# Seven block products for the mixer's output projection, and weight differences formed in the input projection

**Profiler page.** One profiled execution on the slowest core, in us unless ns is written; L12 is line 12 of the kernel. 1 busy time (PEld: TensorE's weight loads), 2 busy tenths in 40 slices (PEclk: granted clock), 3 DMA queues, 4 the chain that ended last, 5 costly groups with the idle time before them and its releaser, 6 DMA issues. The chain is left out here.

```text
span 1817.8 us, 27740 instructions
## 1 busy us (share of the span) xinstructions
PE 1751.4 (96%) x10342; PEld 1602.9 (88%) x10342; DVE 1141.0 (63%) x1354; ACT 782.3 (43%) x1489; POOL 767.2 (42%) x644
## 2 busy tenths in 40 slices
PE   6999999999989999999999989999999999999998
PEld 5999999988867788898788879999999999988887
DVE  6325765765666632413536288888888888677874
ACT  5126773325566432312143255444444444443441
POOL 4001212014444272212127428766666666448642
PEclk9999999998989999999999999999999999999999
DMA  6222111224245263124516722222222222397753
GB/s 169 80 56 62 42 36 49 84 85 122 60 135 191 94 234 121 47 105 145 192 68 210 254 67 73 72 72 72 72 72 72 72 72 72 136 377 236 243 190 121
DMA packets 173569, 215.06 MB, mean 118 GB/s; under 512 B 14695, under 2 KB 122600, under 8 KB 171648
## 3 DMA queue, kind: packets, MB, share of 16 engines
q1 hardware_dynamic: 172560, 213.55, 36.0%
q0 software_dynamic: 896, 0.19, 0.1%
q10 hardware_dynamic: 16, 0.00, 0.0%
HBM read 167.11 MB, written 46.60 MB: 118 GB/s over the span
## 5 line engine op out<-in xcount | busy, mean ns | idle before, releaser
L3901 PE MATMUL ffn_banks<-h_parts,up_hi 128*128 128x384 f32 x1920 | 488.7, 335 | 7.6 <-DVE h_parts L4397 4.5
L3901 PEld LDWEIGHTS ffn_banks<-h_parts,up_hi 128*128 128x128 f32 x1920 | 345.7, 188 | 9.7 <-issue 7.8
L3901 PE MATMUL ffn_banks<-h_parts,up_lo 128*128 128x384 f32 x960 | 320.7, 334 | 0.0
L4287 POOL TENSOR_TENSOR up_lo<-up_raw,up_hi 128x512 fp32r<-128x512 f32 x172 | 258.5, 1518 | 105.2 <-ACT up_hi L4056 74.5
L1000 PE MATMUL proj_banks<-x_hi,in_w_hi 128*128 128x384 f32 x624 | 212.6, 341 | 0.5 <-DVE x_lo L251 0.5
L1000 PE MATMUL proj_banks<-x_hi,in_w_lo 128*128 128x384 f32 x624 | 208.7, 334 | 0.0
L1000 PE MATMUL proj_banks<-x_lo,in_w_hi 128*128 128x384 f32 x624 | 208.6, 334 | 0.0
L3901 PEld LDWEIGHTS ffn_banks<-h_parts,up_lo 128*128 128x128 f32 x960 | 180.2, 188 | 0.0
L4337 POOL TENSOR_TENSOR h_parts<-down_cells,h_parts 128x512 fp32r<-128x512 f32 x69 | 103.2, 1499 | 90.4 <-ACT h_parts L4125 90.3
L4012 PE MATMUL ffn_banks<-h_parts,up_hi 128*128 128x512 f32 x352 | 137.1, 390 | 0.0
L4015 PE MATMUL ffn_banks<-h_parts,up_lo 128*128 128x512 f32 x352 | 137.0, 389 | 0.0
(11 more groups left out here) (574 smaller groups left out, 3803.4 us busy)
## 6 DMA issues: line engine op xcount, KB each, us to landing
up_raw<-in_w_up SPq DMA_DIRECT2D x44, 512.0 KB, 3.9
up_raw<-ffn_gated_rows SPq DMA_DIRECT2D x44, 320.0 KB, 5.8
ffn_gated_rows<-h SPq DMA_DIRECT2D x22, 576.0 KB, 2.8
in_w_raw<-in_w_in SPq DMA_DIRECT2D x24, 512.0 KB, 4.0
down_cells<-down_sums SPq DMA_DIRECT2D x44, 256.0 KB, 4.1
up_raw<-ffn_gated_rows SPq DMA_DIRECT2D x33, 256.0 KB, 3.5
down_sums_cells<-in_w_down SPq DMA_DIRECT2D x7, 1024.0 KB, 6.5
down_sums<-down_sums_cells SPq DMA_DIRECT2D x7, 1024.0 KB
```

The lines of the kernel that those rows point to most:

```text
L3901: ins = nc.tensor.matmul(banks[:, bank, 0:TC], wt[:, j, k, :], parts[:, q, x, k, :], start=(fresh and n == 1), stop=(n == last), skip_grou ...
L4287: nc.gpsimd.tensor_tensor(w_lo[:, j], weights.full(j), w_hi[:, j].bitcast(F32), ALU.subtract).then_inc(weights.split[j], 1)
```

**Timings so far.**

| what | value |
|---|---|
| median of 3 runs | 1819.88 us (1819.06 to 1823.27) |
| the profiled execution: its time, its span | 1819.15 us, 1817.8 us |
| TensorE matmul busy | 1751.4 us (96%) |
| VectorE / ScalarE / GpSimd busy | 1141.0 / 782.3 / 767.2 us |
| mean granted TensorE clock | 0.992 |
| `wo` stage, first product to last addition into h | 629.7 to 731.9 us |

**Reference program.**

```python
h = x + jnp.concatenate([out_a, out_b, out_c], axis=-1) @ lw['w_o']     # (1152 x 1024) @ (1024 x 1024)
...
h = h + memory_attend(rmsnorm(h, lw['norm_mem_g']), mem_k, mem_v, lw)   # ends in @ lw['w_mo']
...
h = h + (jax.nn.silu(ug) * uv) @ lw['w_down']                           # (1152 x 2816) @ (2816 x 1024)
```

**Patch.** The `wo` projection becomes `block_projection`. Tiles 0 to 3 are the near rows, tiles 4 to 7 the far rows, tile 8 is the odd tile. With the activations cut into near/far rows and first/second half of the features (A11, A12, A21, A22) and the weights into W11, W12, W21, W22, the passes in order are

```diff
-class DownSums:
-    STEPS = NF // 2
+class WeightSums:
+    SLOTS = 4
+    DOWN = NF // 2
+    STEPS = DOWN + KD // 2
+    AT_TILE = {6: (0, 1), 7: (2, 3, 4), 8: (5, 6, 7), 9: (8, 9), 10: (10, 11, 12), 11: (13, 14)}
+    AFTER_PAD = {1: range(0, 3), 2: range(3, 9), 3: range(9, 15)}
...
+    def load(self, sp, m):
+        if m >= self.SLOTS:
+            sp.wait_ge(self.stored[m % self.SLOTS], 16 * (m // self.SLOTS))
+        sp.dma_start(self.cells[m % self.SLOTS], self.rows[m]).then_inc(self.landed[m % self.SLOTS], 16)
+
+    def form(self, pool, m):
+        b, done = self.cells[m % self.SLOTS], self.FORMED[m]
+        pool.wait_ge(self.landed[m % self.SLOTS], 16 * (m // self.SLOTS + 1))
+        self.nc.gpsimd.tensor_tensor(b[:, 0, 1], b[:, 0, 1], b[:, 0, 0], ALU.subtract).then_inc(self.formed, 1)
...
+    def store_and_load(self, sp, m):
+        sp.wait_ge(self.formed, self.FORMED[m + 1])
+        sp.dma_start(self.kept[m], self.cells[m % self.SLOTS]).then_inc(self.stored[m % self.SLOTS], 16)
+        if self.SLOTS <= m + self.SLOTS - 1 < self.STEPS:
+            self.load(sp, m + self.SLOTS - 1)
...
 in_projection:
@@ sync, at column tile n
+                for m in C.weight_sums.AT_TILE.get(n, ()):
+                    C.weight_sums.store_and_load(sp, m)
@@ scalar
             def silu(m):
+                if m == 0:
+                    C.weight_sums.wait_stored(act, (0, 1))
...
             def square(r):
+                else:
+                    C.weight_sums.wait_stored(act, (2, 3))
@@ gpsimd, after the padding of buffer number pad
+                for m in C.weight_sums.AFTER_PAD.get(pad, ()):
+                    C.weight_sums.form(pool, m)
...
+def block_projection(nc, C, tag, actT, near, far, odd, weights, sums_at, out, sums, residual, squares, stored, stored_too,
+                     then):
...
+        @block.vector
+        def _(dve):
...
+            for k in range(HK):
+                low_a(P_Q1, k)
+                if k < BY_VECTOR:
+                    dve.wait_ge(b_high, k + 1)
+                    nc.vector.tensor_tensor(b_lo[:, at(P_Q1, k), :], b_cell(P_Q1, k), b_hi[:, at(P_Q1, k), :].bitcast(F32),
+                                            ALU.subtract).then_inc(b_split_first, 1)
+            for k in range(HK):
+                low_a(P_Q2, k)
+            dve.wait_ge(stored_too, 32)
+            for k in range(HK):
+                nc.vector.tensor_tensor(s1[:, k, :], actT[:, k, far_at], actT[:, HK + k, far_at], ALU.add).then_inc(s1_formed, 1)
+            for j in range(TILES + 1):
+                take(P_Q1, j)
+            for n in (P_Q2, P_Q5, P_Q6):
+                for j in range(TILES):
+                    low_a(n + 1, j)
+                    if n == P_Q2:
+                        dve.wait_ge(s1_formed, j + 1)
+                        nc.vector.tensor_tensor(s2[:, j, :], s1[:, j, :], actT[:, j, near_at], ALU.subtract).then_inc(s2_formed, 1)
...
+                    take(n, j)
+                take(n, TILES)
...
 row_projection:
-            for k in by_vector:
-                beside.form(dve, nc.vector, k)
```

More of the change, by code:

```diff
@@ L423 @@
     RING = NormParts.RING
-    ORDER = (0, 3, 1, 4, 5, 6, 7, 2)
-    FREE_AT = {0: 12, 1: 14, 2: 16}
+    ORDER = (3, 4, 5, 6, 7, 2, 0, 1)
     def __init__(self, nc, C, ph, tag, src, gain_col, hi, lo, rows, weights):
@@ L442, in first_weights, with wait_low_free @@
         pass
-    def wait_low_free(self, dve, k, projected):
-        if k == 0:
+    def wait_low_free(self, dve, k, done):
+        if k == self.ORDER[0]:
             dve.wait_ge(self.C.keys_stored, 16)
[L447 to L456, removed]
+        if k < 2:
+            dve.wait_ge(done, self.LOW_FREE_AT)
     def turn(self, pe, i):
@@ L513, in first_weights @@
     def first_weights(self, act):
-        self.C.down_sums.wait_stored(act, DownSums.STEPS)
         for part, pair in enumerate(((A11, A12), (A21, A22))):
@@ L709, in in_projection @@
         w_hi, w_lo, high, split = weights.hi, weights.lo, weights.high, weights.split
+        C.weight_sums.open(ph)
         R = M["blocks"]
@@ L801, in _ @@
                     sp.wait_ge(norm.turned, NP * KD)
+                    for m in range(C.weight_sums.SLOTS):
+                        C.weight_sums.load(sp, m)
                     for t in range(2):
@@ L1549, in _ @@
         def _(sp):
+            sp.sem_inc(C.semaphores_clear, 1)
             def load_up(e):
@@ L1814, in _ @@
         def _(act):
+            act.wait_ge(C.semaphores_clear, 1)
             def up_exp(e):
@@ L1960, in _ @@
         def _(pool):
+            pool.wait_ge(C.semaphores_clear, 1)
             def masked(g):
@@ L2705, in wait @@
         engine.wait_ge(self.landed[i % self.RING], 16 * (i // self.RING + 1))
-WO_SUMS, MO_SUMS = tuple(range(4)), tuple(range(4, NF // 2))
-class DownSums:
-    STEPS = NF // 2
-    def __init__(self, nc, C, A):
-        self.nc = nc
[L2718 to L2721, removed]
-    def open(self, C):
[L2724 to L2743, removed]
@@ new lines, with __init__, wait_stored @@
+class WeightSums:
[4 more added lines that the diff above has]
+    AFTER_PAD = {1: range(0, 3), 2: range(3, 9), 3: range(9, 15)}
+    def __init__(self, nc, A, cells):
+        self.nc = nc
+        halves = [w.rearrange("(r f p) (c x) -> f p r c x", r=2, p=P, c=2) for w in (A["w_down"][0], A["w_o"][0])]
+        self.rows = [halves[0][k] for k in range(self.DOWN)] + [halves[1][k] for k in range(KD // 2)]
+        self.kept = nc.dram_tensor("weight_sums", (self.STEPS, P, 2, 2, 512), F32, kind="Internal").ap()
+        self.cells = [cells[:, 2048 * i:2048 * i + 2048].rearrange("p (r c x) -> p r c x", r=2, c=2) for i in range(self.SLOTS)]
+        self.FORMED = [3 * min(m, self.DOWN) + 4 * max(m - self.DOWN, 0) for m in range(self.STEPS + 1)]
+    def open(self, C):
+        self.landed = [C.sem(f"sums_landed{i}") for i in range(self.SLOTS)]
+        self.stored = [C.sem(f"sums_stored{i}") for i in range(self.SLOTS)]
+        self.formed = C.sem("sums_formed")
+    def load(self, sp, m):
[6 more added lines that the diff above has]
+        self.nc.gpsimd.tensor_tensor(b[:, 0, 1], b[:, 0, 1], b[:, 0, 0], ALU.subtract).then_inc(self.formed, 1)
+        pool.wait_ge(self.formed, done + 1)
+        self.nc.gpsimd.tensor_tensor(b[:, 1, 1], b[:, 1, 1], b[:, 0, 1], ALU.subtract).then_inc(self.formed, 1)
+        pool.wait_ge(self.formed, done + 2)
+        if m < self.DOWN:
+            self.nc.gpsimd.tensor_tensor(b[:, :, 0], b[:, 1:2, 1].to_broadcast([P, 2, 512]), b[:, :, 0], ALU.subtract
+                                         ).then_inc(self.formed, 1)
+        else:
+            self.nc.gpsimd.tensor_tensor(b[:, 0, 0], b[:, 1, 1], b[:, 0, 0], ALU.subtract).then_inc(self.formed, 1)
+            self.nc.gpsimd.tensor_tensor(b[:, 1, 0], b[:, 1, 0], b[:, 1, 1], ALU.subtract).then_inc(self.formed, 1)
+    def store_and_load(self, sp, m):
[3 more added lines that the diff above has]
+            self.load(sp, m + self.SLOTS - 1)
+    def wait_stored(self, engine, slots):
+        for i in slots:
+            engine.wait_ge(self.stored[i], 16 * len(range(i, self.STEPS, self.SLOTS)))
@@ new lines, with __init__, open, place @@
+P_Q1, P_Q2, P_Q5, P_Q6, P_Q3, P_Q7, P_Q4 = BLOCK_PASSES = tuple(range(7))
+class BlockWeights:
+    RING, HK = 12, KD // 2
+    def __init__(self, C, tag, raw, matrix, kept):
+        self.raw, self.matrix, self.kept = raw, matrix, kept
+        self.landed = [C.sem(f"{tag}_b_landed{i}") for i in range(self.RING // 2)]
+    def open(self, more):
+        self.more = more
+    def place(self, b):
+        return b if b < self.RING else b - self.RING if b < 2 * self.RING else b - 3 * self.RING // 2
+    def before(self, b):
+        return None if b < self.RING else b - self.RING if b < 2 * self.RING else b - self.RING // 2
+    def cell(self, b):
+        i = self.place(b)
+        rows = self.raw if i < 6 else self.more
+        return rows[:, i % 6 // 2, 512 * (i % 2):512 * (i % 2) + 512]
+    def block(self, b):
+        n, k = divmod(b, self.HK)
+        if n in (P_Q1, P_Q2, P_Q3):
+            row, half = {P_Q1: (k, 0), P_Q2: (self.HK + k, 0), P_Q3: (self.HK + k, 1)}[n]
+            return self.matrix[P * row:P * row + P, 512 * half:512 * half + 512]
+        row, half = {P_Q5: (0, 1), P_Q6: (1, 1), P_Q7: (0, 0), P_Q4: (1, 0)}[n]
+        return self.kept[k, :, row, half, :]
+    def load(self, sp, b):
+        sp.dma_start(self.cell(b), self.block(b)).then_inc(self.landed[self.place(b) // 2], 16)
+    def wait(self, engine, b):
+        pair = [x for x in range(b // 2 * 2 + 2) if self.place(x) // 2 == self.place(b) // 2]
+        engine.wait_ge(self.landed[self.place(b) // 2], 16 * len(pair))
@@ L2746, in row_projection @@
 def row_projection(nc, C, tag, actT, n_tiles, weights, out, sums, residual=None, loaded=False, squares=None, stored=None,
-                   stored_too=None, kept=None, then=None, order=None, beside=None, steps=()):
```

(33 more changed lines are left out.)

256 lines of the change are left out of this document (added).

**Effect.** Change in run time: +0.56%.

The changed kernel takes 1829.66 us (median of 7 runs, 1826.45 to 1832.07) against 1819.06 us before (7 runs beside them). The ratio is 1.0056, with a 95% interval of 1.0044 to 1.0069: slower by about 10 us, not faster by 9.

What follows compares the result with a forecast made beforehand. TensorE was taken to bound the changed stage, the mixer's output projection: 1819.9 - 11.0 us of products + 2 us of waits = 1811 us, the weight differences hidden in the input projection; range 1806 to 1817 us.

Steps and rivals of the forecast that it cites:

- The products: Mixer's output projection: 384 products of 512 columns instead of 432; 48 x 0.23 = 11.0 us removed, all on TensorE's path.
- VectorE in the block passes: Output projection through the fourth pass: 38 x 1.0 + 22 x 0.69 = 53 us against about 52 of products; 2 us waits.
- The passage to the next stage: From the mixer's output projection to the query projection: the prediction gave no term or size for it.
- the sum: Whole kernel: 1819.9 - 11.0 of products + 2 of waits = 1811 us.
- The weight differences in the input projection: Input projection: GpSimd's 15 steps, about 75 us, hidden in its waits; last six end near 135 to 142, 8 to spare.
- The collisions of GpSimd and VectorE: Block passes: 128x512 VectorE operation 1.32 us beside GpSimd, estimated 0.7 alone; half of 38 beside it, 1.0 us each.
- The way to the other side: VectorE held by GpSimd delays block passes 12 us, late stores hold ScalarE some 3 us: 1824 us; slower: 0.09.

**Why the prediction was wrong.**

The main cause of the outcome, outright: the weight differences that were moved into the input projection end too late, because the queue refills their four places too late, and ScalarE, through it VectorE and through both TensorE, waits for that chain. With nothing changed but the column tiles at which the queue stores and reloads, the kernel took 1819.3 us instead of 1829.7 (ratios to before 1.0002, interval 0.9991 to 1.0014, and 1.0056, interval 1.0044 to 1.0069), and the last product of the input projection started at 399.9 us instead of 413.7 (398.2 before). That is the loss; of the gain that was forecast little came even so, since with the block products alone the kernel was 3.5 us faster and not 9.

Point by point:

- The products. The prediction counted 48 products less, at 0.23 us each, 11.0 us. The stage from first to last product went from 101.0 to 91.6 us: 9.4 us. The count and the price held; the missing 1.6 us lie mostly at the start, where the first product with a low part of the weights came 2.8 us behind the first product of all (650.9 and 648.1 us), against 1.4 us before (631.1 and 629.7 us), at a mean granted clock of 0.67 from 648 to 651 us.
- VectorE in the block passes. The prediction saw it as long as the products and gave 2 us of waits. Its size was near: from 648 to 701.6 us, about the first four passes, VectorE was busy in 50.8 of 53.6 us, where 53 were reckoned, many operations running alone at 0.68 us. But TensorE did not wait for it: it was busy in 91.99 of the 92.1 us of the stage. With the block products alone TensorE started at the full clock and waited once for VectorE, 1.35 us; that stage took 91.5 us, the same.
- The passage to the next stage. Nothing was put down for it, and it costs more than all the waits inside. The last tile to be finished is now one whose squares ScalarE must still sum in this stage, so TensorE waits 4.8 us instead of 1.7, and the products behind it, at a mean granted clock of 0.79 instead of 1.00, take 7.3 us instead of 5.9. That is 4.5 us, for which the sum had no term. With the squares of that tile moved behind the border the wait fell to 3.7 us; the rest, 2 us over before, VectorE's addition at 742.1 us behind three scalings among it, was only read from the trace. With the block products alone the kernel gained 0.19% (interval 0.05% to 0.33%), about 3.5 us, where the sum said 9.
- The weight differences in the input projection: the step that failed. The prediction said that the last six of GpSimd's 15 steps follow its third padding of a convolution buffer, at 101.2 us, and end near 135 to 142 us, with 8 us to spare. That padding itself came at 124.8 us and the last step ended at 163.8. Three things were left out. The sum priced GpSimd's 75 us of subtractions as if data were always there, but each of the four places is stored and loaded again by a queue whose stores stand behind column tiles 6 to 11: GpSimd waited 13.2 and 5.9 us for loads between 76 and 101 us, while the transfers ran at 158 GB/s from 60 to 90 us and then had to run at 357 and 384. With the subtractions left out and the transfers kept, ScalarE still waited 8.4 us; with the stores and loads issued earlier GpSimd waited 4.4 us instead of 19.1, that padding came at 107.9 us and the last step ended at 143.7. The subtractions themselves took 86.5 us instead of 75, drawn out where they met operations of VectorE. And the fourth padding, for which GpSimd used to stand waiting, is in its order behind the steps, so a late chain delays it too: with the places moved so that ScalarE's wait for the stores was gone, it waited 7.4 us for that padding instead, and the kernel still took 1827.1 us (interval of the ratio 1.0018 to 1.0061, which overlaps that of the changed kernel).
- The collisions of GpSimd and VectorE were expected in the block passes and not in the input projection. There a low part of weights took 3.06 us instead of 1.23 at 50.5 and again at 61.7 us. TensorE did not wait behind the first; behind the second it waited 2.15 us and then ran at a mean granted clock of 0.66 from 65 to 70 us. With the subtractions left out the low part took 1.23 us and TensorE waited 0.2 us, and the lag of the stage near 131 us went from 3.9 to 0.4 us (both against before, reckoned from the same early tile). The Trainium skill, page "SBUF — State Buffer", section "Who interferes with whom", says that a VectorE instruction with two SBUF inputs contends with a GpSimd instruction that reads SBUF, and calls this an exclusive lock; the trace agrees: GpSimd's 2.38 us operation from 50.12 us ended at 52.5 us, and VectorE's, begun at 50.53, ended 1.1 us behind that, at 53.6.
- The way to the other side was named: late stores that hold ScalarE, for 3 us, beside 12 us for VectorE in the block passes, which gave 1824 us. The input projection lost 15.5 us, five times the 3, and the 12 did not come; a kernel slower by over 0.3% had been given a chance of 0.09.

So the sum as the profiled executions show it: -9.4 us of products, +4.5 us of passage, +15.5 us in the input projection, together +10.6. Of the 15.5 us, some 10 came with the wait for the late chain at 158.6 to 165.7 us and the lower clock behind it (0.50 from 165 to 170 us), and the rest before it, behind the drawn-out operations of VectorE.

What stays open: in the profiled execution with the earlier stores the input projection is 1.7 us behind before, and from the first product of the output projection to the last of the query projection it takes 207.9 us instead of 212.8, so the kernel should be 3 us ahead. That execution, the fastest of the 12, took 1814.9 us, but their median is 1819.3. One execution of each kernel was profiled, so how the others differ from it is not known.

**What to carry to other kernels.**

Work that is put into the idle time of an engine has a refill as well as a run time: write down, for each place of its ring, when the queue that refills it gets there, in the order in which that queue stands, and only then say when the last step ends. Everything that the engine did after an idle wait, however small, becomes late when the new work is late; removing the wait on the result alone shows little then. And when tiles are finished in another order, look at what the last one still owes at the end of its stage.

**What the hardware showed that was not expected.**

A 128x512 subtraction in GpSimd took 1.28 us next to a VectorE that left it alone and 1.8 to 2.4 us where their operations met (2.27 and 2.44 us in the input projection), and VectorE's operations were drawn out alike: even operations of 128x24 and 128x36 that took 0.13 to 0.20 us in the kernel before took 0.8 to 1.3 us at 139 to 144 us, when GpSimd was busy without a break.

The lower clock followed waits of TensorE, but not every one: after 4.8 us idle at the border its next 7.3 us had a mean granted clock of 0.79, where the same products behind 1.7 us idle had 1.00 (the upper level, 2.4 GHz, throughout; 0.79 is a mixture with 1.2 GHz). In the input projection the changed kernel had 0.66 from 65 to 70 us, behind a wait of 2.15 us, and the run with the moved squares, whose code is the same there, had 1.00 behind a wait of 2.25 us; its lag behind the kernel before was 1.5 us smaller at 85 to 88 us. So a part of the difference between these two executions is this clock. The Trainium skill, page "TensorE: Matmul & The Clock Gate", section "What's actually happening", says that the throttled state is the default and that activity releases it; the trace agrees: behind the wait of 7.1 us the granted clock was 0.50 from 165 to 170 us, all at the lower level, and 1.00 again from 175 us, while TensorE worked on.
